# Four kinds of loads in the output stage of a hybrid attention block: issued by SyncE in place of GpSimd

### What is the reference?

```
# x: (2, 8192, 1024); one layer
h = rms_norm(x, ln_pre_mix)
z = h @ w_in + b_in                                   # split into the parts below
c_q, c_kv, k_r, fq, fk, fv, f_logit, ga_logit, gb_logit = split(z)
# mixer A: latent attention, 8 heads, 96-wide queries and keys (64 plain + 32 rotary), 64-wide values
o_mla = causal_attention(q_mla, k_mla, v_mla, scale=96 ** -0.5)
# mixer B: forgetting attention, 8 heads of 64, bias F_t - F_s from cumulated log forget gates
o_fox = causal_attention(q_fox, k_fox, v_fox, scale=64 ** -0.5, log_f_cum)
merged = sigmoid(ga_logit) * (o_mla @ w_o_mla) + sigmoid(gb_logit) * (o_fox @ w_o_fox)
x = x + rms_norm(merged @ w_out, ln_post_mix)
h2 = rms_norm(x, ln_pre_mlp)
x = x + rms_norm(square(relu(h2 @ w_ff1)) @ w_ff2, ln_post_mlp)
```

### What was edited?

`ho_ld` (own rows, 4 loads of 1 MB), `ot_ld` (attention outputs, 6 of 512 KB), `xo_ld` (residual rows, 16 of 512 KB) and `h2_ld` (normalised rows, 4 of 1 MB) are planned on and issued by SyncE. Their waits and the data they move are as before; the build-time simulation is run anew on the changed plan. SyncE also issues the key, value and query loads of the attention.

```diff
     def load_ot(j, m):
-        P.on("pool", 0, "ot_ld", j, m)
+        P.on("sp", 0, "ot_ld", j, m)
...
             if oc == 7:
-                P.on("pool", 0, "ho_ld", j - 1)
+                P.on("sp", 0, "ho_ld", j - 1)
...
     def W(j, t):
-        P.on("pool", 0, "xo_ld", j, t)
+        P.on("sp", 0, "xo_ld", j, t)
...
-    ps = [(0.0, lambda: P.on("pool", 0, "ho_ld", 3))]
+    ps = [(0.0, lambda: P.on("sp", 0, "ho_ld", 3))]
...
-    ps.append((0.0, lambda: P.on("pool", 0, "h2_ld", 0)))
+    ps.append((0.0, lambda: P.on("sp", 0, "h2_ld", 0)))
...
-        ps.append((0.0, lambda j=j: P.on("pool", 0, "h2_ld", j)))
+        ps.append((0.0, lambda j=j: P.on("sp", 0, "h2_ld", j)))
...
-    P.on("pool", 0, "h2_ld", 3)
+    P.on("sp", 0, "h2_ld", 3)
...
# in gpsimd(); the same four branches are added to sync(), with sp.wait_ge in place of pool.wait_ge
-                elif name == "ho_ld":
-                    j, = ix
-                    for sem, value in final(*Y_TASKS):
-                        pool.wait_ge(sem, value)
-                    if j != 3:
-                        pool.wait_ge(*done("gate", j + 1, 7, 1))
-                    pool.wait_ge(*done("ho_st", j))
-                    e.dma_start(out=h2T[:].rearrange("p c t -> p (c t)"), in_=HOS[j]).then_inc(*signal(*task))
...
-                elif name == "xo_ld":
-                    j, t = ix
-                    for sem, value in final(*Y_TASKS):
-                        pool.wait_ge(sem, value)
-                    if 4 * j + t:
-                        pool.wait_ge(*done("W_add", *prev4(j, t, 1)))
-                    r0 = j * 512 + t * 128
-                    e.dma_start(out=xo_t[:], in_=xo[r0:r0 + 128, :]).then_inc(*signal(*task))
```

More of the change, by code:

```diff
@@ L1974, in gpsimd @@
                     e.tensor_tensor(out=yo[:, t % 2, :], in0=yo[:, t % 2, :], in1=x1l[:, t % 2, :], op=ALU.add).then_inc(*signal(*task))
-                elif name == "ho_ld":
-                    j, = ix
-                    for sem, value in final(*Y_TASKS):
-                        pool.wait_ge(sem, value)
-                    if j != 3:
-                        pool.wait_ge(*done("gate", j + 1, 7, 1))
-                    pool.wait_ge(*done("ho_st", j))
-                    e.dma_start(out=h2T[:].rearrange("p c t -> p (c t)"), in_=HOS[j]).then_inc(*signal(*task))
-                elif name == "ot_ld":
-                    j, m = ix
-                    for sem, value in final(*Y_TASKS):
-                        pool.wait_ge(sem, value)
[L1987 to L1993, removed]
                 elif name == "sg_ld":
@@ L2015, in gpsimd @@
                     e.dma_start(out=H2T[j].rearrange("p (c t) -> p c t", c=8)[:, :, t * 128:(t + 1) * 128], in_=h2st[:]).then_inc(*signal(*task))
[L2016 to L2022, removed]
                 elif name == "a_st":
@@ L2040, in sync @@
                     e.dma_start(out=xt[:, n % 4, :], in_=xb[n * 128:(n + 1) * 128, :]).then_inc(*signal(*task))
+                elif name == "xo_ld":
+                    j, t = ix
+                    for sem, value in final(*Y_TASKS):
+                        sp.wait_ge(sem, value)
+                    if 4 * j + t:
+                        sp.wait_ge(*done("W_add", *prev4(j, t, 1)))
+                    r0 = j * 512 + t * 128
+                    e.dma_start(out=xo_t[:], in_=xo[r0:r0 + 128, :]).then_inc(*signal(*task))
+                elif name == "h2_ld":
+                    j, = ix
+                    sp.wait_ge(*done("H2_st", j, 3))
+                    sp.wait_ge(*done("gate", 0, 7, 1))
+                    if j:
+                        sp.wait_ge(*done("FF1", j - 1, 31))
+                    e.dma_start(out=h2T[:], in_=H2T[j].rearrange("p (c t) -> p c t", c=8)).then_inc(*signal(*task))
+                elif name == "ot_ld":
+                    j, m = ix
+                    for sem, value in final(*Y_TASKS):
+                        sp.wait_ge(sem, value)
+                    sp.wait_ge(*done("o_st", 4 * j + 2 * m))
+                    sp.wait_ge(*done("o_st", 4 * j + 2 * m + 1))
+                    if m:
+                        sp.wait_ge(*done("oT", j, 1))
+                    elif j:
+                        sp.wait_ge(*done("oT", j - 1, 3))
+                    e.dma_start(out=otu[:].rearrange("p s f -> p (s f)"), in_=OD[j, m]).then_inc(*signal(*task))
+                elif name == "ho_ld":
+                    j, = ix
+                    for sem, value in final(*Y_TASKS):
+                        sp.wait_ge(sem, value)
+                    if j != 3:
+                        sp.wait_ge(*done("gate", j + 1, 7, 1))
+                    sp.wait_ge(*done("ho_st", j))
+                    e.dma_start(out=h2T[:].rearrange("p c t -> p (c t)"), in_=HOS[j]).then_inc(*signal(*task))
                 elif name == "gbcA_ld":
```

### Where does the old version spend its time?

The page is one execution under the profiler, slowest core; times in us unless marked ns, Lnnn a source line. Parts: engine busy times, 40 slices in busy tenths (PEclk is TensorE's granted clock), DMA queues, the critical chain, the costliest instruction groups (busy, mean ns, idle before and its releaser), DMA issues.

```text
span 2110.7 us, 50704 instructions; the slowest of 8 cores (2069.1 to 2110.7 us)
## 1 busy us (share of the span) xinstructions
PE 1911.9 (91%) x18290; PEld 1120.3 (53%) x18534; DVE 788.8 (37%) x1614; ACT 1290.4 (61%) x1828; POOL 469.7 (22%) x566
## 2 busy tenths in 40 slices
PE   4777887799999998989989999899999999999998
PEld 2444664366666665655555555545555554444443
DVE  5666555555455553410000011426422547110111
ACT  4444663378788877879979988864766742111221
POOL 8212210211101111010000010336434444121211
PEclk9999998999999999999999999999999999999987
DMA  7897877477955767574585435844454445464201
GB/s 159 201 212 177 187 186 167 114 171 186 201 151 141 192 161 161 143 184 146 160 206 155 130 81 140 229 145 132 131 150 129 139 129 175 153 204 135 60 1 60
DMA packets 143595, 320.99 MB, mean 152 GB/s; under 512 B 29852, under 2 KB 77879, under 8 KB 139128
## 3 DMA queue, kind: packets, MB, share of 16 engines
q1 hardware_dynamic: 115970, 221.19, 39.3%
q0 software_dynamic: 22720, 83.33, 17.0%
q10 hardware_dynamic: 4662, 13.22, 1.7%
HBM read 256.60 MB, written 99.29 MB: 169 GB/s over the span
## 4 chain that ended last, share of the span: by engine, by line
PE 72%; ACT 9%; DMA 6%; issue 5%; DVE 5%; POOL 1%; SPq 1%; ACTq 0%; DVEq 0%; POOLq 0%; another core or an unknown queue 0%
PE yb L1123 22%; PE sp L1261 17%; PE oa L1284 9%; ACT PT L1546 7%; PE sp L1333 5%; PE sp L1123 4%; PE yb L1333 3%; PE oa L1333 3%; PE yb L1307 2%; DMA KTf<-kfst_k 2%; PE oa L1123 2%; DMA KTm<-kust 1%; PE yb L1150 1%; DMA VV<-Vf 1%; DMA SG<-tg 1%
## 5 line engine op out<-in xcount | busy, mean ns | idle before, releaser
L1546 ACT ACTIVATE PT<-sp 128x1024 bf16<-128x1024 f32 x960 | 940.8, 1022 | 253.1 <-PE sp L1261 236.6
L1261 PE MATMUL sp<-QQ,KT 96*128 96x512 bf16 (+12 forms) x3328 | 641.5, 302 | 54.1 <-ACT PT L1546 32.2
L1284 PEld LDWEIGHTS oa<-VV,PT 128*128 128x128 bf16 x7680 | 358.4, 98 | 194.9 <-issue 19.5
L1284 PE MATMUL oa<-VV,PT 128*128 128x65 bf16 x7680 | 394.9, 194 | 13.2 <-DVE rd L1749 7.0
L1261 PEld LDWEIGHTS sp<-QQ,KT 96*128 96x128 bf16 (+1 forms) x3328 | 237.1, 99 | 189.1 <-issue 93.1
L1123 PE MATMUL yb<-h2T,wG 128*128 128x512 bf16 x747 | 197.1, 382 | 3.9 <-ACT tg L1528 0.7
L1927 POOL COPY hTo<-hT 128x256 bf16<-128x256 bf16 x64 | 58.1, 927 | 384.4 <-DVE hT L1407 352.5
L1749 DVE RECIPROCAL rd<-oa 128x4 f32<-128x4 f32 x64 | 11.5, 180 | 281.9 <-PE oa L1284 281.8
L1123 PE MATMUL yb<-wfv,hT 128*128 128x512 bf16 x401 | 104.3, 393 | 10.8 <-DVE qmst L1407 3.7
L1546 ACT ACTIVATE PD<-sp 128x512 bf16<-128x512 f32 (+3 forms) x256 | 93.6, 444 | 30.1 <-PE sp L1266 27.1
L1123 PE MATMUL yb<-hT,wfk 128*128 128x512 bf16 x353 | 92.3, 402 | 18.4 <-DVE kfst_k L1405 9.1
(11 more groups left out here) (355 smaller groups left out, 2578.3 us busy)
## 6 DMA issues: line engine op xcount, KB each, us to landing
xt<-xb SPq DMA_DIRECT2D x64, 512.0 KB, 7.0
VV<-Vm SPq DMA_DIRECT2D x40, 520.0 KB, 6.8
VV<-Vf SPq DMA_DIRECT2D x40, 520.0 KB, 4.7
KT<-KTm SPq DMA_DIRECT2D x80, 256.0 KB
KT<-KTf SPq DMA_DIRECT2D x80, 256.0 KB
SG<-tg ACTq DMA_DIRECT2D x24, 512.0 KB, 3.1
tg<-SG POOLq DMA_DIRECT2D x24, 512.0 KB, 4.1
KT<-KR SPq DMA_DIRECT2D x80, 128.0 KB
```

What stands on the lines that cost most here:

```text
L1261: i = e.matmul(SP[sp][:, off:off + N], lhsT=KT[0:dk, n % NKV, (kb % 16) * 128:(kb % 16 + 1) * 128], rhs=QQ[0:dk, u % NQ, c0:c0 + N], start ...
L1284: i = e.matmul(OA[a][:, s * 65:(s + 1) * 65], lhsT=p128, rhs=VV[:, n // 2 % NVV, vo:vo + 65], start=new, stop=(last and blocks == 1))
L1546: i = e.activation(out=dst, in_=src, func=AF.Exp, scale=float(96 ** -0.5) if pr < 4 else 0.125)
```

### What were the times without the change?

| what | before |
|---|---|
| median of 3 runs | 2088.77 us (2082.4 to 2092.0) |
| profiled execution, span of the slowest core | 2110.7 us (cores 2069.1 to 2110.7) |
| TensorE matmul busy | 1911.9 us (91%) |
| ScalarE busy | 1290.4 us (61%) |
| VectorE busy | 788.8 us (37%) |
| GpSimd busy | 469.7 us (22%) |
| GpSimd's (software) DMA queue | 83.33 MB, 17.0% of 16 DMA engines' span |
| SyncE's DMA queue | 221.19 MB, 39.3% |
| chain that ended last | TensorE 72%, ScalarE 9%, DMA 6% |

### What was expected?

The prediction took the kernel as bound by TensorE from about 923 us on. Its terms, -3 - 1 - 4.65 + 6 + 1, summed to about -2 us, giving 2087 us with a range of 2074 to 2103 us.

### What happened to the run time?

Run time went up by 0.95%.

The changed kernel is slower: 2108.7 us median (11 runs) against 2088.64 us for the kernel before (11 runs) in the same group, ratio 1.0095 with a 95% interval of 1.0076 to 1.0114, so 20 us. Repeated in a later group of runs the ratio was 1.0099 (1.0079 to 1.0119).

What follows compares the result with a forecast made beforehand.

Steps and rivals of the forecast that it cites:

- Moved links of the chain: Attention-output load (4.29 us) and residual-row load (4.71 us) on the chain setting the end: a third, 3 us, gained.
- GpSimd's issue time: Roughly 0.53 us GpSimd spends on each issue comes back on a mostly idle engine: perhaps 1 us gained on the chain.
- The collision: Weight loads' collision moves from about 1067 us to near 925 us: 4.65 us gained there, about 6 us lost here.
- The cost at the new place: All twelve weight loads leaving near 925 us: about 6 us lost.
- The 4.65 us: TensorE's loss between 1060 and 1100 us, expected to be gained once the weight loads leave earlier.
- SyncE's new waits: Waits close to TensorE's program order, so keys and values seldom late on SyncE: 1 us lost.
- The way to the other side: Early weight loads slow gate stores and keys some 50 us, SyncE waits: about 2104 us; chance of slower 0.17.
- Its price for the joint departure: Early weight-load burst in the slower case: three times 4.65 us, less the 4.65 us saved.
- Its other 10 us: In the slower case, 10 us more for SyncE standing in a wait while keys are due.
- the prediction's main line: All twelve weight loads leave near 925 us; the sum is about -2 us, 2087 us; chance of the same 0.66.
- this outside chance: Slower case, about 2104 us, from the early weight-load burst and a waiting SyncE; chance of slower 0.17.

### Why was the prediction wrong?

The prediction was no change, 2087 us, as a small sum of four terms. The kernel took 2108.7 us, 0.95% slower (0.76 to 1.14%).

The main cause of the measured outcome, about half of it, is the joint departure of the twelve weight loads. With the own-row loads gone from GpSimd, nothing ahead of the weight loads in its order waits for TensorE any more, and eight loads for the output projection and four for the first MLP product leave within 7 us near 910 us, just as block 3 of the attention starts. The DMA engines are full from 920 to 960 us (share 1.01), value loads take a median of 29.5 us to land in place of 15.7, and TensorE stands: from 880 to 1010 us it waited 10.0 us for values and keys, as the mean of the cores, against 3.1 us before. Its granted clock drops: the mean over 960 to 1000 us was 0.62, between its two levels of 1.2 GHz (0.5) and 2.4 GHz (1.0), where it had been 1.00. Holding only those loads back in the changed kernel, all orders the same, took it from 2105.84 to 2095.22 us on one chip (1.0099 to 1.0052 of the kernel before), and the wait for values and keys went to 0; sending them together in the kernel before made that one slower by 0.39% (0.26 to 0.53%). So about half of the loss is shown to be this. The path depends on the rest: in that last kernel TensorE's waits for values stayed at 3.2 us, and it stood for ScalarE, which stood 9.8 us for slow stores of gate values. Neither the twelve together alone nor the moved loads alone gave the long waits for values; the changed kernel, which has both, did.

Point by point:

- Moved links of the chain, 3 us gained: wrong in sign. The chain again holds one load of attention outputs and one of residual rows, of 10.87 and 11.65 us where they had 4.29 and 4.71, though at other times. The issue itself was never the cost: 0.53 us of GpSimd against 0.34 us of SyncE. What went with the longer loads is what ran beside them. On GpSimd the load of attention outputs near 1290 us stood ahead of a 1 MB weight load in one queue; on SyncE it leaves 0.34 us after it, and TensorE waits 5.7 us. With the weight loads held and this load put back on GpSimd the wait fell from 5.8 to 1.8 us.
- GpSimd's issue time, 1 us gained: no run shows it. GpSimd was idle for 281 us from 916 us on.
- The collision moved from about 1067 us to the start of block 3: right as a mechanism, and its gain was real (3.07 us more TensorE work from 1060 to 1100 us, with 4.65 us forecast from all the idle time of that stretch, of which 1.58 us stayed; over 1010 to 1260 us, where two of the spread departures had been, TensorE was idle 7.0 us less in the mean of the cores). The cost at the new place, put at 6 us, was the term most wrong. The net of gain and cost was forecast at 1.35 us lost and measured, by holding the loads, at 8.1 us of mean span and 10.6 us of the medians. The 4.65 us came from four loads; here twelve leave together, beside the first own rows, two broadcast gains and the first keys and values of the block, and the sum had no term for the clock. By windows of all cores the first stretch, 880 to 1010 us, lost 12.4 us more to idle TensorE and 16.2 us more to the clock.
- SyncE's new waits, 1 us lost: too small. With weight loads spread and the same compute orders, the loads on SyncE cost 8 us of mean span over the same loads on GpSimd (2084.4 against 2076.4 us). The term was for late keys and values, and TensorE's waits for those were no longer (5.5 against 6.6 us). What was late were the moved loads themselves: own rows took 10.7 us to land and not 6.3, and TensorE waited 5.2 us for them and 5.7 us for attention outputs in the mean of the cores, against 1.5 and 2.3 us with all of them on GpSimd. With the weight loads held, putting attention outputs alone back on GpSimd gave 2 us and own and residual rows alone 1.5 us, each within the noise; waits for values and keys near 1080 us grew in their place. That the two waits together make up the 8 us is likely and not shown.
- Left out: the plan's simulation is run anew and reorders TensorE, ScalarE and VectorE too. Alone this cost 0.20% (-0.13 to 0.54%), so some 4 us, or nothing. It puts a gate product ahead of the last attention groups of block 2, where a late load of own rows can't be covered.

The way to the other side that the prediction named, the early weight loads slowing gate stores and keys for some 50 us, with 2104 us as its time, was near to what came; the loads of the first MLP weights took 51.8 us to land. Its price for the joint departure, 9.3 us net (three times 4.65 us less the 4.65 us saved), lies between the 8.1 and 10.6 us that holding the loads gave back. Its other 10 us, for a SyncE that stands in a wait while keys are due, came near by luck: the 8 us that SyncE cost came with late moved loads and not with late keys. The joint departure itself was expected in the prediction's main line as well; only its larger price was left to this outside chance.

The Trainium skill states in "Trainium Kernel Development and Optimization" (Key Constraints) that transfers issued by SyncE, ScalarE and GpSimd run on the same 16 DMA engines and interleave, and that another issuer only saves issue time. The traces agree on the saving: an issue took 0.34 us in place of 0.53, and own rows came no sooner for it (10.8 against 6.3 us). What stood ahead of a load changed with its issuer, though, and with it the landing: with the weight loads held, the first load of attention outputs landed in 11.1 to 18.2 us on SyncE, behind own rows, and in 3.9 to 7.9 us on GpSimd, ahead of the weight loads. "DMA: Bandwidth & Descriptors" (Queues, rings and completion order) says that each DMA engine takes turns between the queues that have work for it. That fits the 10.7 us of own rows on SyncE's queue, which also held key, value and gain loads, beside three weight loads that left 1.2 us ahead on GpSimd's; no run here isolates it.

### What carries over to other kernels?

A wait in an engine's order also holds back everything behind it, and that may be what spaces out large transfers. Before a waiting task is moved off a queue, list what stood behind it, and give those tasks a wait of their own if their place in time matters. When orders come from a simulation, compare the orders of all engines, not only the two that were edited. A collision is to be priced by how much is sent at once, and by what the clock does after TensorE has stood, not by the price of a smaller one seen elsewhere.

### What did the runs show of the hardware?

The granted clock fell in the wake of short waits. In the changed kernel 5.7 us of waiting for attention outputs near 1290 us came with a clock of 0.83 over 1280 to 1300 us. In the kernel before, a wait for values there came with 0.83 over 1300 to 1310 us, on its slowest core; in the mean of the cores the clock loss from 1260 to 1360 us was 0.2 us before and 4.7 us after. In the longer thin stretch, 30.86 and 31.86 us busy of 40 from 880 to 960 us, the clock was 0.95 and then 0.83, and it was 0.62 for the next 40 us although TensorE was then busy for 34.96 of them. Where the kernel before sent the same twelve loads together, with 8.6 us more idle time in that stretch than the plain kernel before, the clock loss was 6.6 us; the changed kernel, with 12.4 us more idle time, lost 18.5. Two executions of the changed kernel lost 18.5 us of clock with 22.8 us idle and 12.4 us with 23.9 us idle: how much the clock took did not follow from the sum of the idle time alone.

A load of 520 KB took a median of 29.5 us, and one of them 40.1 us, to land on SyncE's queue while GpSimd's queue held the twelve weight loads and SyncE's own the moved loads. It took 18.8 us with the twelve together and the moved loads on GpSimd, and 4.0 us with the weight loads spread and the moved loads on SyncE.

A slow store held the engine that fills its buffer: with the twelve weight loads together in the kernel before, stores of 512 KB took 13.1 us in place of 2.6 to land, ScalarE stood 9.8 us for them in the mean of the cores, and TensorE waited 8.6 us longer for ScalarE.
